# RMS squares summed from the transposed input, and a threshold search whose small operations have one source

### What is the reference?

```python
h = rms_norm(x, norm_g)                      # x: (1, 1024, 1024)
proj = h @ w_in                              # 6 heads of q, k, v; indexer iq, ik, iw; pool; GLA; gates
q = rms_norm(aq, att_q_gain) * 64 ** -0.5
k = rms_norm(ak, att_k_gain)                 # per head of 64
s = relu(einsum('bqhd,bsd->bqhs', iq, ik))   # indexer, 4 heads
score = einsum('bqhs,bqh->bqs', s, iw)       # causal, else -inf
_, idx = lax.top_k(score, 256)               # the 256 best keys of each query
...                                          # softmax attention over them, pool mixer, gated linear attention
y = concatenate([ya, yb, yc]) @ w_out
return x + y
```

### What was edited?

Front: the token-order tiles `x_tok`, their loads and squares go. ScalarE squares each transposed chunk (`x_sq`, two buffers; the two of k step 0 straight into `sq_sum`), VectorE adds them to `sq_sum` behind `hT_lo`, and eight matmuls of one column with a vector of ones sum over the partitions, into eight free columns of bank 0 behind tile 0 of the last k step. `w_iq` is loaded behind the last chunk. VectorE makes `rtmp` from PSUM, now behind `wiq_lo`.

Keys: the squares move from ScalarE to VectorE, each in front of its sum; four ahead of the `ikgT` memset, four between the score additions. `k_summed` now counts once, behind `ktmp`.

Search: bit values become constants, so the table `bits` and its 32 memsets go; `ahead`, `undo` and `cand` have a single tensor as source (`cand` takes `undo` as a per-partition scalar). `NORM_AT` shifts by one pass in each entry. The mask's scaling by 1e30 is one instruction with its addition; GpSimd adds -1e30 to `valid` in slot 7 for it.

The order is the same; the three small instructions have changed their kind. The diff, cut to its core:

```diff
-NORM_AT = (3, 4, 6, 7, 11, 12, 15, 16)
+NORM_AT = (4, 5, 7, 8, 12, 13, 16, 17)
...
                     i = 2 * k + half
                     if i >= 8:
                         sp.wait_ge(hT_ready, i - 7)
+                        sp.wait_ge(x_squared, i - 7)
                     sp.dma_start(x_raw[:, i % 8, :], d["xT"][k * P:(k + 1) * P, 512 * half:512 * half + 512]).then_inc(xT_in[i % 8], 16)
-            for t in range(T):
-                if t >= 2:
-                    sp.wait_ge(x_squared, t - 1)
-                sp.dma_start(x_tok[:, t % 2, :], d["x"][tiles(t), :]).then_inc(x_in[t % 2], 16)
-                load_w(K + t)
             sp.dma_start(w_iq[:, :, :], d["w_iq"]).then_inc(iq_in, 16)
+            for i in range(K, 2 * K):
+                load_w(i)
...
+                    if k == K - 1 and t == 0:
+
+                        pe.wait_ge(sq_added, 2 * K)
+                        for u in range(T):
+                            last = mm(bank[0][:, SSC + u:SSC + u + 1], sq_sum[:, tiles(u)], ones[:, :], start=False, stop=(u == T - 1),
+                                      skip_group_check=True)
+                        last.then_inc(ss_made, 1)
...
                 run(hT_hi[:, k, cols], x_raw[:, i % 8, :], ACT.Copy, scale=norm_g[:, k:k + 1]).then_inc(hi_ready, 1)
-
-            for t in range(T):
-                act.wait_ge(x_in[t % 2], 16 * (t // 2 + 1))
-                run(x_tok[:, t % 2, :], x_tok[:, t % 2, :], ACT.Square, accum_out=ss[:, t:t + 1]).then_inc(x_squared, 1)
+                if i >= 4:
+                    act.wait_ge(sq_added, i - 1)
+                run(sq_sum[:, cols] if k == 0 else x_sq[:, i % 2, :], x_raw[:, i % 8, :], ACT.Square).then_inc(x_squared, 1)
 
             act.wait_ge(iq_in, 16)
             act.wait_ge(hT_ready, 2 * K)
+            act.wait_ge(sq_added, 2 * K)
...
-            for n in range(31):
-                own.step(vec.memset(bits[:, n:n + 1], 1 << (30 - n)))
-            own.step(vec.memset(bits[:, 31:32], 0))
-            own.wait()
-            dve.wait_ge(x_squared, T)
-            vec.tensor_scalar(rtmp[:, :], ss[:, :], 1.0 / D, EPS, ALU.mult, ALU.add).then_inc(ms_ready, 1)
-
+                dve.wait_ge(x_squared, i + 1)
+                if k == 0:
+                    dve.sem_inc(sq_added, 1)
+                else:
+                    dve.wait_ge(sq_added, i - 1)
+                    vec.tensor_tensor(sq_sum[:, cols], sq_sum[:, cols], x_sq[:, i % 2, :], ALU.add).then_inc(sq_added, 1)
             dve.wait_ge(wiq_rounded, 1)
             vec.tensor_tensor(flat(wiq_lo[:, :, :]), flat(w_iq[:, :, :]), flat(wiq_hi[:, :, :]).bitcast(F32), ALU.subtract).then_inc(wiq_split, 1)
 
+            dve.wait_ge(ss_made, 1)
+            vec.tensor_scalar(rtmp[:, :], bank[0][:, SSC:SSC + T], 1.0 / D, EPS, ALU.mult, ALU.add).then_inc(ms_ready, 1)
+
             def sum_keys(t):
-                dve.wait_ge(k_squared, t + 1)
-                vec.tensor_reduce(kss[:, t, :], ksq[:, t % 2, :].rearrange("p (h n) -> p h n", h=HEADS), axis=AX.X,
-                                  op=ALU.add).then_inc(k_summed, 1)
-
-
-            dve.wait_ge(a_kept, T)
+                dve.wait_ge(a_kept, t + 1)
+                k = a_tok[:, t, IGW + IH:WA]
+                link(vec.tensor_tensor(ksq[:, t % 2, :], k, k, ALU.mult))
+                own.step(vec.tensor_reduce(kss[:, t, :], ksq[:, t % 2, :].rearrange("p (h n) -> p h n", h=HEADS), axis=AX.X, op=ALU.add))
+
+
+            for t in range(T // 2):
+                sum_keys(t)
...
+            sum_keys(T // 2)
             for h in range(IH):
                 dve.wait_ge(dots_relu, h + 1)
                 if h >= 1:
                     dve.wait_ge(dots_added, h)
                 vec.scalar_tensor_tensor(out=scores[:, :], in0=relus[:, h % 2, :], scalar=iw[:, h:h + 1],
                                          in1=scores[:, :] if h else valid[:, :], op0=ALU.mult, op1=ALU.add).then_inc(dots_added, 1)
-                sum_keys(h)
-            for t in range(IH, T):
-                sum_keys(t)
+                if h < IH - 1:
+                    sum_keys(T // 2 + 1 + h)
+            own.wait()
+            vec.tensor_scalar(ktmp[:, :], flat(kss[:, :, :]), 1.0 / HD, EPS, ALU.mult, ALU.add).then_inc(k_summed, 1)
...
-            link(vec.tensor_tensor(cand[:, :], pat[:, :], bits[:, 0:1], ALU.bitwise_xor))
+            link(vec.tensor_scalar(cand[:, :], pat[:, :], 1 << 30, None, ALU.bitwise_xor))
             for n in range(31):
-                own.step(vec.tensor_tensor(ahead[:, :], cand[:, :], bits[:, n + 1:n + 2], ALU.bitwise_xor))
+
+                own.step(vec.tensor_scalar(ahead[:, :], cand[:, :], 1 << (29 - n) if n < 30 else 0, None, ALU.bitwise_xor))
                 count(cand[:, :].bitcast(F32), ALU.is_ge)
-                link(vec.scalar_tensor_tensor(out=undo[:, :], in0=cnt[:, :], scalar=float(TOPK), in1=bits[:, n:n + 1],
-                                              op0=ALU.is_lt, op1=ALU.mult))
-                link(vec.tensor_tensor(cand[:, :], ahead[:, :], undo[:, :], ALU.bitwise_xor))
+                link(vec.tensor_scalar(undo[:, :], cnt[:, :], float(TOPK), float(1 << (30 - n)), ALU.is_lt, ALU.mult))
+                link(vec.tensor_scalar(cand[:, :], ahead[:, :], undo[:, :], None, ALU.bitwise_xor))
...
-            link(vec.tensor_scalar(upto, upto, -NEGM, NEGM, ALU.mult, ALU.add))
             mask = valid[:, :]
-            link(vec.tensor_tensor(mask, mask, upto, ALU.add))
+            dve.wait_ge(valid_moved, 1)
+            link(vec.scalar_tensor_tensor(out=mask, in0=upto, scalar=-NEGM, in1=mask, op0=ALU.mult, op1=ALU.add))
...
+                if s == 7:
+
+                    pool.wait_ge(dots_added, 1)
+                    gp.tensor_scalar(valid[:, :], valid[:, :], NEGM, 1.0, ALU.add, ALU.mult).then_inc(valid_moved, 1)
```

More of the change, by code:

```diff
@@ L67 @@
 WARM = 6
+SSC = 480
 OUT_PARTS = [(0, 512), (512, 768), (768, D)]
@@ L111, in program @@
         neghalf = sb("neghalf", [P, T * HEADS])
-        ss = sb("ss", [P, T])
+        ones = sb("ones", [P, 1])
         rtmp = sb("rtmp", [P, T])
@@ L126, in program @@
         ahead = sb("ahead", [P, 1], U32)
-        bits = sb("bits", [P, 32], U32)
         need = sb("need", [P, 1])
@@ L169, in program @@
                ("a_tok", [P, T, WA], F32, ATOK),
-               ("x_raw", [P, 8, 512], F32, XS), ("x_tok", [P, 2, D], F32, XS + 16384),
+               ("x_raw", [P, 8, 512], F32, XS), ("x_sq", [P, 2, 512], F32, XS + 16384), ("sq_sum", [P, S], F32, XS + 20480),
                ("nl", [P, T, GKW], F32, NL), ("gk", [P, T, GKW], F32, GKT)])
@@ L213, in program @@
         (hT_hi, hT_lo, wa_hi, wa_lo, wg_hi, wg_lo, wv_hi, wv_lo, raw, w_iq, wiq_hi, wiq_lo, ik_hi, ik_lo, iq_hi, iq_lo,
-         a_tok, x_raw, x_tok, nl, gk, v_tok, kT, q_tok, qT_hi, qT_lo, kT_hi, kT_lo, nlp, pscale, scores, relus, ikgT,
+         a_tok, x_raw, x_sq, sq_sum, nl, gk, v_tok, kT, q_tok, qT_hi, qT_lo, kT_hi, kT_lo, nlp, pscale, scores, relus, ikgT,
          iq_tok, ksq, sp_r, gate, nl_hi, tri_r, nl_lo, xu_hi, xu_lo, xu_raw, kd, ed, qs, ks, kd7, wpd, band, eb, enb,
@@ L219, in program @@
                 "hT_hi hT_lo wa_hi wa_lo wg_hi wg_lo wv_hi wv_lo raw w_iq wiq_hi wiq_lo ik_hi ik_lo iq_hi iq_lo a_tok "
-                "x_raw x_tok nl gk v_tok kT q_tok qT_hi qT_lo kT_hi kT_lo nlp pscale scores relus ikgT iq_tok ksq sp_r "
+                "x_raw x_sq sq_sum nl gk v_tok kT q_tok qT_hi qT_lo kT_hi kT_lo nlp pscale scores relus ikgT iq_tok ksq sp_r "
                 "gate nl_hi tri_r nl_lo xu_hi xu_lo xu_raw kd ed qs ks kd7 wpd band eb enb ed7 pg_tok u_halo pooledT att "
@@ L239, in program @@
         xT_in = [sem(f"xT_in{i}") for i in range(8)]
-        x_in = [sem(f"x_in{i}") for i in range(2)]
         w_in = [sem(f"w_in{i}") for i in range(RAW)]
@@ L247, in program @@
         hi_ready, hT_ready, w_ready, own_rounded = (sem(n) for n in ("hi_ready", "hT_ready", "w_ready", "own_rounded"))
-        x_squared, ms_ready, rstd_ready = sem("x_squared"), sem("ms_ready"), sem("rstd_ready")
+        x_squared, sq_added, ss_made, ms_ready, rstd_ready = (sem(n) for n in ("x_squared", "sq_added", "ss_made", "ms_ready", "rstd_ready"))
         a_made, a_kept, b_made, b_kept, iq_made, iq_kept = (
@@ L257, in program @@
             sem(n) for n in ("dots_made", "dots_relu", "dots_added", "mask_ready"))
-        k_squared, k_summed, rk_ready, k_normed, kT_made, kT_kept = (
-            sem(n) for n in ("k_squared", "k_summed", "rk_ready", "k_normed", "kT_made", "kT_kept"))
+        k_summed, valid_moved, rk_ready, k_normed, kT_made, kT_kept = (
+            sem(n) for n in ("k_summed", "valid_moved", "rk_ready", "k_normed", "kT_made", "kT_kept"))
         q_squared, q_summed, q_normed, qT_made, qT_kept = (
@@ L781, in _ @@
             run(flat(iq_hi[0:IDIM, :, :]), bank[4][0:IDIM, :], ACT.Copy).then_inc(iq_rounded, 1)
-            def square_keys(t):
-                if t >= 2:
-                    act.wait_ge(k_summed, t - 1)
```

(7 more changed lines are left out.)

6 lines of the change are left out of this document (1 added, 5 removed).

### Where does the old version spend its time?

One profiled execution on the slowest core, in us unless ns is written; L12 is line 12 of the kernel. 1 busy time (PEld: TensorE's weight loads), 2 busy tenths in 40 slices (PEclk: granted clock), 3 DMA queues, 4 the chain that ended last, 5 costly groups with the idle time before them and its releaser, 6 DMA issues.

```text
span 258.1 us, 3739 instructions; the slowest of 8 cores (254.6 to 258.1 us)
## 1 busy us (share of the span) xinstructions
PE 225.6 (87%) x1309; PEld 200.1 (77%) x1309; DVE 172.3 (67%) x341; ACT 127.6 (49%) x241; POOL 164.2 (64%) x160
## 2 busy tenths in 40 slices
...
GB/s 119 284 284 310 202 261 224 262 222 72 120 101 120 82 151 110 60 102 86 102 19 88 119 123 103 86 36 109 92 267 165 244 308 282 3 0 85 0 0 81
DMA packets 18052, 35.38 MB, mean 137 GB/s; under 512 B 2529, under 2 KB 9202, under 8 KB 17778
## 3 DMA queue, kind: packets, MB, share of 16 engines
q1 hardware_dynamic: 18034, 35.15, 46.6%
HBM read 34.62 MB, written 0.52 MB: 136 GB/s over the span
## 4 chain that ended last, share of the span: by engine, by line
DVE 40%; PE 33%; DMA 15%; POOL 5%; issue 3%; ACT 2%; SPq 1%; DVEq 0%
DVE relus L1068 15%; DMA raw<-in_w_g 6%; PE ps L385 6%; PE ps L386 5%; DMA raw<-in_w_a 5%; DVE cand L1091 5%; PE ps L387 5%; DVE undo L1089 5%; PE ps L671 4%; PE ps L650 4%; DMA w_iq<-in_w_iq 4%; DVE ahead L1087 3%; PE ps L640 2%; POOL wa_lo L1250 2%; DVE a_tok L1075 2%
## 5 line engine op out<-in xcount | busy, mean ns | idle before, releaser
L1256 POOL TENSOR_TENSOR own_lo<-raw,own_hi 128x384 fp32r<-128x384 f32 (+2 forms) x40 | 52.3, 1317 | 24.6 <-ACT own_hi L798 24.4
L1068 DVE TENSOR_SCALAR_CACHE_REDUCE relus<-scores,cand 128x1024 uint8<-128x1024 f32 x32 | 40.7, 1272 | 0.0
L798 ACT ACTIVATE own_hi<-raw 128x384 fp32r<-128x384 f32 (+2 forms) x40 | 23.0, 577 | 20.6 <-PE ps L387 18.1
L385 PE MATMUL ps<-wa_hi,hT_hi 128*128 128x468 f32 x64 | 24.6, 384 | 2.2 <-DVE hT_lo L1018 2.2
L386 PE MATMUL ps<-wa_lo,hT_hi 128*128 128x468 f32 x64 | 24.8, 387 | 0.0
L387 PE MATMUL ps<-wa_hi,hT_lo 128*128 128x468 f32 x64 | 24.6, 384 | 0.0
L1018 DVE SCALAR_TENSOR_TENSOR hT_lo<-x_raw,norm_g,hT_hi 128x512 fp32r<-128x512 f32 x16 | 17.4, 1130 | 9.6 <-ACT hT_hi L760 9.3
L671 PE MATMUL ps<-kd,xu_hi 128*128 128x384 f32 x56 | 20.0, 409 | 3.4 <-DVE kd L1131 2.4
L1144 DVE SCALAR_TENSOR_TENSOR xu_lo<-xu_raw,rstd,xu_hi 128x512 fp32r<-128x512 f32 x14 | 15.2, 1088 | 10.3 <-ACT xu_hi L850 10.3
L1361 POOL TENSOR_TENSOR wo_lo<-wo_raw,wo_hi 128x1024 fp32r<-128x1024 f32 x8 | 20.9, 2606 | 0.7
L385 PE MATMUL ps<-wv_hi,hT_hi 128*128 128x288 f32 x64 | 19.6, 307 | 0.5 <-PE ps L387 0.3
...
## 6 DMA issues: line engine op xcount, KB each, us to landing
...
```

Source lines behind the costliest of these rows:

```text
L385: mm(out, a_hi, b_hi, start=start, stop=False, **more)
L798: run(own_hi[m % RING][:, 0:own_width(m)], raw[:, i % RAW, 0:own_width(m)], ACT.Copy).then_inc(own_rounded, 1)
L1068: link(vec.tensor_scalar(out=seen[:, 0:S], in0=scores[:, :], scalar1=threshold, scalar2=None, op0=op, op1=ALU.add, accum_out=cnt[:, :]))
L1256: gp.tensor_tensor(own_lo[m % RING][:, 0:width], raw[:, (NSHARED + m) % RAW, 0:width], own_hi[m % RING][:, 0:width].bitcast(F32), ALU.subt ...
```

### How fast was the old version?

| what | us |
|---|---|
| median of the runs shown (2) | 261.04 (260.23 to 261.86) |
| the profiled execution's own time | 259.85 |
| its span, first to last instruction, slowest core (4) | 258.1 |
| spans of the eight cores | 254.6 to 258.1 |
| busy: TensorE / VectorE / GpSimd / ScalarE | 225.6 / 172.3 / 164.2 / 127.6 |
| mean granted TensorE clock, core 4 | 0.927 of full speed |

### What was predicted before the run?

TensorE was taken as the bound, losing time in three waits ended by VectorE and the slow clock after them. 8.9 + 10.3 + 7.8 - 1.4 = 25.6 us off 259.85 gives 234.25, 235.4 with 1.2 added; range 228 to 248.

### Faster or slower?

Faster: a run takes 7.0% less time than it did.

The changed kernel takes 243.02 us (median of 11 runs, 241.5 to 251.5) against 261.3 us: ratio 0.9297, 95% interval 0.9265 to 0.9329. That is 18.3 us off; the forecast had taken off 25.6 (235.4 us, range 228 to 248). The direction and the range held; the time is 7.6 us above the forecast, and this is what had to be explained.

The account below looks back on a forecast made before the run.

Parts of the forecast that it names:

- the small instructions: VectorE's search: `cand`, `undo`, `ahead` fall to about 0.16 us each, saving 18.3 us, so the search lasts 64.2 us.
- Rival (a): Search: the small instructions still wait for GpSimd, giving 247.5 us, or 248.7 with the 1.2 added; chance 0.09.
- the two later waits: TensorE's waits in slots 8 and 14 vanish with half their slow stretches, gaining 10.3 and 7.8 us.
- The additions: Front, VectorE: 14 additions of squares 128x512; a chunk with its `hT_lo` taken at 2.2 us, two medians.
- eight one-column matmuls: Front, TensorE, behind tile 0 of the last chunk: 0.7 to 1.0 us together, 0.8 taken.
- pair of key square and sum: Front, VectorE: 1.3 us each; four end near 55.2, delaying the dots by 0.5 us.
- 8.9 us for the front: Front: the indexer ends at 54.7 instead of 64.13, 9.4 us earlier, less 0.5 us of delay to the dots.
- The signs of being right: No indexer, `a_tok` or `kd` waits, small instructions about 0.16 us, search 64 us, clock 1.00 from 45 to 185 us.
- The charge for GpSimd: Slots 11 to 13: GpSimd's slow `own_lo` and its extra slot 7 work cost 1.4 us.
- w_v splits end near 61: Front, GpSimd: the w_v splits behind the waiting `rstd` end near 61 us, against 70 before.
- (b): VectorE bounds the front at 3.35 us a chunk: 249.2 us, or 250.4 with the 1.2 added; chance 0.07.
- (c): Front: each chunk's handshake runs in series at 4.8 us, 13.3 us slower, 273.2 or 274.3 us; chance 0.02.

Follow-up runs that it names:

- e7: The changed kernel with `ahead` computed two elements wide (128x2), still from one source: 248.88 us, ratio 0.9470.
- e2: The kernel before, old front kept, with only the change's search, key normalisation passes and mask: 243.94 us, ratio 0.9328.
- e3: The changed kernel plus 16 unread matmuls where TensorE stood still, 6 before the first dots, 10 before the first own chunk: 239.75 us, ratio 0.9175.
- e9: The changed kernel with earlier w_g loads and w_v splits, own chunk 2 rounded earlier, three key squares before the `ikgT` memset: 237.57 us, ratio 0.9067.
- e12: The changed kernel with the 16 filler matmuls of e3 moved behind slot 4, where TensorE is never idle: 243.19 us in its one undisturbed run.
- e6: e3 plus 10 filler matmuls ahead of the third state step, where TensorE waits for `kd`: 240.51 us, ratio 0.9155.
- e11: e6 plus 5 filler matmuls ahead of the second state step, at the wait for `xu_lo`: 237.84 us, ratio 0.9091.
- e10: e9 plus filler matmuls in the two late stand-stills, 5 before the second and 10 before the third state step: 236.42 us, ratio 0.9037.
- e1: The kernel before with only the new front, old search, passes and mask kept: 257.43 us in its one undisturbed run.

### Why was the forecast right, and where it fell short?

**Right: the small instructions.** `nmx` of the earlier trace rows was the right row to price them by, although only four of its six fell into GpSimd's splits of w_out: 151 and 154 ns came. `cand`, which takes its second operand as a per-partition scalar, needs 215 ns, which makes 1.7 of the 2.2 us by which the search is longer than the forecast's 64.2; the key normalisations, 856 ns against 709, make another 1.2, and the other two small instructions give 0.5 back. Rival (a) did not happen; e7 shows that it would have, at two elements.

**Right: the two later waits.** The search alone (e2) brought 17.5 us where 10.3 + 7.8 - 1.4 = 16.7 were worked out. In core 1 no `a_tok` wait is left, in cores 2, 4 and 7, which come to slot 8 earlier, one of 1.0 us that ends at 115.5 to 118.3: the working had the eighth key tile at 111.9, and its "no wait, by 2 us" holds in core 1 only because that core is late. The end from `turn_scaled` on lasted 241.3 - 159.9 = 81.4 us in core 1, as long as before (258.1 - 176.7).

**Mis-sized: parts of the front.** The additions took 1.24 us each on average, `hT_lo` 0.92: 2.16 for the pair against 2.2, and the rest as forecast or earlier. The eight one-column matmuls took 48.37 - 46.67 = 1.7 us against 0.8: the trace has them as 16 records. The earlier trace rows could have told: its "x4" belongs to two matmuls of the code, not four, which gives twice the price. This is 0.9 of the 1.1 us by which the indexer ended later than forecast (55.8 against 54.7). The pair of key square and sum took 1.6 us beside GpSimd's splits, not 1.3, so that four of them ended at 57.5 and not near 55.2, and the dots were held by 1.1 us, not by 0.5.

**The term that failed: 8.9 us for the front.** It was won, less 1 us, by 56 us, and then lost again. The signs of being right included a granted clock of 1.00 from 45 to 185 us; the working had charged half a microsecond of stand-still and no slow stretch behind it, although show one behind each stand-still and the forecast credited exactly this for the two later waits. In core 1 the sum closes: 1.1 us (indexer) + 1.1 (stand-still) + 6.8 (clock), less the 0.5 charged, is 8.5, and `turn_scaled` came at 159.9 against the forecast 151.1, 8.8 later. (The 7.6 us of the times are 1.2 less, as the forecast had added these for a profiled execution that was faster than the median.) e3, e9 and e12 show that the loss hangs on the stand-still.

**Luck.** Core 2, which kept the clock, still comes to `turn_scaled` 3.1 us later than forecast (2.7 of it are 1.1 for the indexer, 1.1 of stand-still less the 0.5 charged, and 1.0 for `a_tok`). Its span of 233.0 is near the forecast's 232.5 only because its end then lasts 78.8 us and not 81.4. The sign of the clock missed a second time, too: at 168 to 182 us every core fell to 0.50 to 0.57, behind the waits for `xu_lo` and `kd`. The kernel before has the same stretch (core 4: 0.69 in 192 to 196 us, 0.50 in 196 to 200), so it cost the forecast nothing; it is what e6, e11 and e10 fill.

**The charge for GpSimd** was 1.4 us for slots 11 to 13; the one wait for `own_lo` in the list of core 1 is 0.8 us, at 122, right behind the turned keys of slot 8. That step was a little too dear. "w_v splits end near 61" was right (62.0), and yet in cores 0, 5 and 6 the `own_lo` behind them came 2.6 to 3.2 us late: the text had looked at that time without asking when TensorE would want the first own chunk.

**Rivals (b) and (c)** did not happen: the last addition ended at 39.0 us, ahead of the forecast's 42.

What stays open: why the same stand-still costs one core its clock and not another (core 1 and core 2 above; in e9, core 5 kept it behind 2.1 us at 50 to 54 us). The runs show that a core without a stand-still of TensorE in a stretch kept the full clock there, and that one of 1.1 us can be enough to lose it; they don't show when it is, and stand-stills of graded length were not tried. Nor does any run explain why the search of e1 took 1 to 2 us longer than that of the kernel before.
